# Normed input rows of chunks 5 to 9 go through DRAM and are turned by VectorE instead of TensorE, in a two-layer hybrid encoder

**Trace summary.** One profiled execution on the slowest core, in us unless ns is written; L12 is line 12 of the kernel. 1 busy time (PEld: TensorE's weight loads), 2 busy tenths in 40 slices (PEclk: granted clock), 3 DMA queues, 4 the chain that ended last, 5 costly groups with the idle time before them and its releaser, 6 DMA issues.

```text
span 2248.9 us, 32444 instructions
## 1 busy us (share of the span) xinstructions
PE 2214.5 (98%) x12450; PEld 1577.5 (70%) x12450; DVE 1243.2 (55%) x2409; ACT 614.0 (27%) x1415; POOL 563.8 (25%) x660
## 2 busy tenths in 40 slices
PE   8999999999999999999999999999999999999998
PEld 6557578874446888877775575888744468877786
DVE  3555467587766445555236554665877654555442
ACT  3221233474332111111132212334743311111111
POOL 1103454154311111111111044541442121111111
PEclk9999999999999999999999999999999999999999
DMA  4002122633657988878540021335346589878883
GB/s 159 21 20 74 58 94 94 155 123 118 196 173 291 340 297 290 283 271 288 144 133 22 24 71 56 107 107 125 113 149 197 182 284 348 286 269 298 292 290 75
DMA packets 179541, 388.84 MB, mean 173 GB/s; under 512 B 12182, under 2 KB 63898, under 8 KB 179387
## 3 DMA queue, kind: packets, MB, share of 16 engines
q1 hardware_dynamic: 162042, 344.68, 44.6%
q0 software_dynamic: 15264, 41.95, 7.5%
q10 hardware_dynamic: 2080, 0.13, 0.1%
HBM read 329.77 MB, written 56.96 MB: 172 GB/s over the span
## 4 chain that ended last, share of the span: by engine, by line
PE 89%; DVE 7%; ACT 2%; DMA 1%; issue 1%; POOL 0%; SPq 0%; DVEq 0%; ACTq 0%; POOLq 0%
PE ps L1993 86%; DVE TMP L1804 1%; PE ps L2012 1%; DVE HT L1935 1%; DVE HT L1359 1%; ACT SCR L1137 1%; DVE SCR L1359 1%; DVE SCR L1809 1%; DMA HT<-h_sample,idxs 1%; DVE TMP L1809 0%; PE ps L2045 0%; DVE TMP L1359 0%; DVE small L1692 0%; DMA MID<-w_in 0%; ACT RING L1137 0%
## 5 line engine op out<-in xcount | busy, mean ns | idle before, releaser
L1993 PE MATMUL ps<-MID,HT 128*128 128x512 f32 (+3 forms) x2560 | 682.8, 491 | 4.1 <-DVE HT L1359 2.1
L1993 PEld LDWEIGHTS ps<-HT,MID 128*128 128x128 f32 x4096 | 554.4, 190 | 16.8 <-issue 15.4
L1993 PE MATMUL ps<-HT,MID 128*128 128x160 f32 (+1 forms) x4096 | 557.8, 298 | 1.4 <-DVE HT L1359 1.3
L1993 PEld LDWEIGHTS ps<-MID,HT 128*128 128x128 f32 (+1 forms) x2560 | 299.5, 157 | 286.4 <-issue 245.7
L1993 PE MATMUL ps<-RING,HT 128*128 128x256 f32 (+2 forms) x1760 | 387.3, 389 | 0.0
L1993 PEld LDWEIGHTS ps<-RING,HT 128*128 128x128 f32 (+1 forms) x1760 | 313.0, 190 | 58.8 <-issue 16.3
L1993 PE MATMUL ps<-HT,RING 128*128 128x512 f32 (+1 forms) x960 | 349.7, 522 | 0.0
L1993 PEld LDWEIGHTS ps<-HT,RING 128*128 128x128 f32 x960 | 180.2, 190 | 153.3 <-issue 145.2
L1935 DVE STREAM_TRANSPOSE HT<-HT 32x256 f32<-32x256 f32 x576 | 251.0, 436 | 18.4
L1368 DVE SCALAR_TENSOR_TENSOR HT<-HT,ps 128x160 f32<-128x160 f32 (+1 forms) x128 | 40.9, 319 | 396.7 <-ACT HT L1321 394.8
L931 POOL DMA_INDIRECT y_prompt<-SCR,idxp x32 | 50.3, 1573 | 583.8 <-ACT SCR L1331 542.9
(11 more groups left out here) (285 smaller groups left out, 2099.5 us busy)
## 6 DMA issues: line engine op xcount, KB each, us to landing
MID<-w_gate SPq DMA_DIRECT2D x32, 2048.0 KB, 8.9
MID<-w_up SPq DMA_DIRECT2D x32, 2048.0 KB, 14.9
MID<-w_down SPq DMA_DIRECT2D x32, 2048.0 KB
RING<-w_in SPq DMA_DIRECT2D x20, 1024.0 KB, 5.3
SCR<-cs_rows SPq DMA_DIRECT2D x20, 1024.0 KB, 5.2
p_rows<-SCR SPq DMA_DIRECT2D x12, 768.0 KB
HT<-p_rows SPq DMA_DIRECT2D x48, 192.0 KB, 3.6
y_sample<-RING SPq DMA_DIRECT2D x16, 512.0 KB, 4.5
```

The costliest lines, as they stand in the source:

```text
L1993: return pe.matmul(out, a, b, start=start, stop=stop)
```

**Old kernel.**

- median of 3 runs: 2247.63 us (2246.94 to 2248.57)
- the profiled execution: 2250.38 us, of which the span is 2248.9 us
- PE busy: 2214.5 us, 98% of the span
- DVE, ACT, POOL busy: 1243.2, 614.0, 563.8 us
- first stage, layer 0 and 1: ends at 60.26 and 1179.75 us of the span

**Task.**

```python
for l in range(DEPTH):                                   # DEPTH = 2
    h = _rmsnorm(x, mix_norm[l])
    aq, ak, av, sz, sxbc, sdt, mq, mk, mv, mo, mi, mf = jnp.split(h @ w_in[l], offsets, axis=-1)
    ya = _window_attention(...)      # 4 heads, 2 kv heads, window 128, q and k rms-normed
    yb = _ssd_mixer(...)             # conv, silu, bidirectional SSD scan
    yc = _mlstm_mixer(...)           # bidirectional mLSTM scan
    x = x + jnp.concatenate([ya, yb, yc], axis=-1) @ w_out[l]
    x = x + _expert_choice_ffn(_rmsnorm(x, ffn_norm[l]), ...)   # 16 experts, top-k tokens each
def _rmsnorm(x, g):
    return x * lax.rsqrt(jnp.mean(x * x, -1, keepdims=True) + 1e-6) * g
```

**Change tried.**

1. `XB = 5`: chunks 0 to 4 keep the path over PE, in both layers. For chunks 5 to 9 DVE multiplies the rows by their factor and by the gains (`weigh_x`, four scalar_tensor_tensor of 128 by 256) into one of three buffers `XP`; SP stores 512 KB to DRAM (`x_store`), waits for the landing, and issues four loads of 128 KB, one for each 32 partitions (`x_blocks`); DVE turns 32 by 32 blocks of all 1024 columns at once into `hT` (`turn_x`). SP's order is store 5, then for each c: store c+1, loads of c. Store c+1 waits for its landing before the loads of c are issued. The third weigh ahead waits for the turn three before it.
2. The gains are needed along a row: PE spreads them by 8 matmuls (`spread_gains`, banks 3 and 7), ACT copies them to SBUF (`GAINS`) behind square 1. In layer 1 this is PE's first work, in layer 0 it follows turn_x(0).
3. ACT's order becomes: squares 2, 3, scale 2, squares 4, 5, evac 0, scale 4, then square c with evac c-5.
4. Layer 0 begins with a memset of zeros and four matmuls of 384 columns on them (`run_idle`), before the wait for the constants.
5. Attention: ACT makes `attn_product` for all n; `ml_output(9)` moves from n = 3 to n = 4; PE's `turn_p` of the next chunk stands later in its iteration (n = 1 and n = 8), and the wait for the affinities comes one k-step of the projection later.

The core of the diff (left out: the shifted counts of `scratch_stored` and `par_loaded`, which follow from the new DMAs):

```diff
+XB = 5
+X_STORED = 16 * (NC - XB)
+def ht_at(c):
+    return 2 * c + 2 if c < XB else XB + c + 1
...
+        IDLE = TMP[:, D:D + 3 * P]
+        GAINS = TMP[:, 0:D]
+        XP = [Z[:, 0:4, 256:512], Z[:, 4:8, 256:512], XSF[:, 3328:4352].rearrange("p (b w) -> p b w", b=4)]
...
+    def x_store(c):
+        sp.wait_ge(scaled_odd, 2 + c - XB + 1)
+        sp.dma_start(xnr[(c - XB) * P:(c - XB + 1) * P, :].rearrange("t (b w) -> t b w", b=4), XP[c % 3]).then_inc(scratch_stored, 16)
+        sp.wait_ge(scratch_stored, 16 * (c - XB + 1))
+    def x_blocks(c):
+        if c >= XB + 2:
+            sp.wait_ge(ht_copied, ht_at(c - 2))
+        rows = xnr[(c - XB) * P:(c - XB + 1) * P, :]
+        for b in range(4):
+            sp.dma_start(XN[c][32 * b:32 * b + 32, :].rearrange("p (a w) -> p a w", a=4),
+                         rows[:, 256 * b:256 * (b + 1)].rearrange("(a j) w -> j a w", a=4)).then_inc([par_loaded, cst_loaded][c % 2], 16)
+    x_store(XB)
+    for c in range(XB, NC):
+        if c + 1 < NC:
+            x_store(c + 1)
+        x_blocks(c)
...
-    for c in range(2, NC):
+    act.wait_ge(ht_made, 1 if layer else 3)
+    link(act.copy(GAINS[:, 0:512], ps[:, 3, :]))
+    link(act.copy(GAINS[:, 512:1024], ps[:, 7, :]), softplus_exp)
+    square(2)
+    square(3)
+    scale_x(2)
+    square(4)
+    square(5)
+    evac(0)
+    scale_x(4)
+    for c in range(6, NC):
         square(c)
-        if c % 2 == 0:
-            scale_x(c)
-        if c >= 3:
-            evac(c - 3)
+        evac(c - 5)
+    evac(NC - 5)
+    evac(NC - 4)
...
-        if n == 0:
-            attn_product(6)
+        if n + 6 < NC:
+            attn_product(n + 6)
...
+    def weigh_x(c):
+        if c == XB:
+            dve.wait_ge(softplus_exp, 1)
+        dve.wait_ge(rooted, c + 1)
+        if c >= XB + 3:
+            dve.wait_ge(scratch_stored, 16 * (c - 2 - XB))
+        x, g = XN[c].rearrange("p (k b i) -> p k b i", b=4, i=32), GAINS.rearrange("p (k b i) -> p k b i", b=4, i=32)
+        for b in range(4):
+            out = XP[c % 3][:, b, :].rearrange("p (k i) -> p k i", i=32)
+            link(dve.scalar_tensor_tensor(out=out, in0=x[:, :, b, :], scalar=rs[:, c:c + 1], in1=g[:, :, b, :],
+                                          op0=ALU.mult, op1=ALU.mult), scaled_odd if b == 3 else dve_chain, wait=b == 3)
+    def turn_x(c):
+        base = seen["blocks"][c % 2]
+        dve.wait_ge([par_loaded, cst_loaded][c % 2], base + 64 * ((c - XB - (c - XB) % 2) // 2 + 1))
+        link(dve.transpose(hT[:, :, c * P:(c + 1) * P].rearrange("p k (a j) -> p a k j", a=4),
+                           XN[c].rearrange("p (a k i) -> p a k i", a=4, k=KD)), ht_copied)
     keep_ht(0)
-    for c in range(1, NC):
+    for c in range(1, XB):
         if c % 2 == 1:
             scale_x(c)
         keep_ht(c)
         if c == 3:
+            weigh_x(XB)
             scale_first()
+            weigh_x(XB + 1)
+    weigh_x(XB + 2)
+    for c in range(XB, NC):
+        turn_x(c)
+        if c + 3 < NC:
+            weigh_x(c + 3)
...
-        if n < 7:
-            dve.wait_ge(sq_made, n + 1)
-        else:
-            attn_product(n)
+        dve.wait_ge(sq_made, n + 1)
...
         if n == 3:
             ml_gate(NC - 2)
+        if n == 4:
             ml_output(NC - 1)
...
+    def run_idle(n):
+        for _ in range(n):
+            mm(ps[:, 3, 0:3 * P], IDLE[:, 0:P], IDLE)
+    if layer == 0:
+        pe.wait_ge(first_scaled, 1)
+        run_idle(4)
...
+    def spread_gains():
+        pe.wait_ge(par_loaded, seen["par"])
+        for k in range(KD):
+            last = mm(ps[:, 3 + 4 * (k // 4), k % 4 * P:(k % 4 + 1) * P], pr("gmix")[:, k:k + 1].to_broadcast([P, P]), ident)
+        last.then_inc(ht_made, 1)
+    if layer > 0:
+        spread_gains()
     turn_x(0)
+    if layer == 0:
+        spread_gains()
...
-    for c in range(2, NC):
+    for c in range(2, XB):
         turn_x(c)
         if c > 2 or layer == 0:
             unit(c - 1)
-    unit(NC - 1)
+    for c in range(XB - 1, NC):
+        unit(c)
...
-        out_proj(n, 0, 2 if n > 1 else 4, 5)
-        if n + 1 in BY_ROWS:
-            turn_p(n + 1, 0)
+        out_proj(n, 0, 2 if n > 1 else 4, 6)
         if n < 2:
             scores(n + 2, 1)
         if n + 1 in BY_ROWS:
+            turn_p(n + 1, 0)
             turn_p(n + 1, 1)
-        out_proj(n, 0, 5, 6)
+        out_proj(n, 0, 6, 7)
         if n + 1 in BY_ROWS:
             turn_p(n + 1, 2)
-        out_proj(n, 0, 6, 7)
-        if n + 1 in BY_ROWS:
             turn_p(n + 1, 3)
         out_proj(n, 0, 7, 8)
...
-    out_proj(n, 0, 3, 4)
+    out_proj(n, 0, 3, 5)
     pe.wait_ge(aff_made, NC - NP)
     for j in range(4):
         last = pe.transpose(ps[:, 5, j * P:(j + 1) * P], AFTM[:, j], ident)
     last.then_inc(aff_turned, 1)
-    out_proj(n, 0, 4, 5)
```

More of the change, by code:

```diff
@@ L171, in program @@
         yrr = nc.dram_tensor("y_rows", (T, 512), F32, kind="Internal").ap()
+        xnr = nc.dram_tensor("x_norm_rows", ((NC - XB) * P, D), F32, kind="Internal").ap()
         mrr = nc.dram_tensor("m_rows", (8 * NC, P), F32, kind="Internal").ap()
@@ L512, in counts @@
         def counts(layer):
-            return {"x": 16 * layer, "scatter": 16 * E * layer, "halves": 16 * (E + 1) * layer,
+            return {"x": 16 * layer, "par": 16 * (layer + 1) + 64 * len(range(XB + 1, NC, 2)) * layer,
+                    "blocks": [16 * (layer + 1) + 64 * len(range(XB + 1, NC, 2)) * layer, 16 + 64 * len(range(XB, NC, 2)) * layer], "scatter": 16 * E * layer, "halves": 16 * (E + 1) * layer,
                     "gather": [16 * layer * len(range(j, E, 3)) for j in range(3)],
@@ L611, in m_load @@
                                      bass.AP(tensor=mrr.tensor, offset=c * 8 * P, ap=[[0, P], [1, 8 * P]])).then_inc(rows_loaded[c % 3], 16)
-                    sp.wait_ge(scratch_stored, 48)
+                    sp.wait_ge(scratch_stored, X_STORED + 48)
                     sp.wait_ge(state_made, len(STEPS))
@@ L631, in _ @@
                                 sp.dma_start(yrr[h * P:(h + NC // 2) * P, :].rearrange("(c t) w -> t c w", t=P), XS[:, h:h + NC // 2]).then_inc(scratch_stored, 16)
-                            sp.wait_ge(scratch_stored, 80)
+                            sp.wait_ge(scratch_stored, X_STORED + 80)
                             for b in range(4):
@@ L659, in move_p @@
                         sp.dma_start(rows, PSCF[n % 2]).then_inc(scratch_stored, 16)
-                        sp.wait_ge(scratch_stored, 80 + 16 * (n - 2))
+                        sp.wait_ge(scratch_stored, X_STORED + 80 + 16 * (n - 2))
                         if n >= 4:
@@ L1026, in _ @@
                     square(1)
-                    for c in range(2, NC):
+                    act.wait_ge(ht_made, 1 if layer else 3)
[9 more added lines that the diff above has]
+                    for c in range(6, NC):
                         square(c)
-                        if c % 2 == 0:
-                            scale_x(c)
-                        if c >= 3:
-                            evac(c - 3)
+                        evac(c - 5)
+                    evac(NC - 5)
+                    evac(NC - 4)
                     for u in range(NC - 3, NC):
                         evac(u)
-                    act.wait_ge(par_loaded, 16 * (layer + 1))
+                    act.wait_ge(par_loaded, seen["par"])
                     link(act.activation(NEGA, pr("alog"), ACT.Exp), softplus_exp)
@@ L1374, in quarter @@
                         return ps[:, b, :].rearrange("p (k t) -> p k t", k=4)
-                    dve.wait_ge(par_loaded, 16 * (layer + 1))
+                    if layer == 0:
+                        link(dve.memset(IDLE, 0.0), first_scaled)
+                    dve.wait_ge(par_loaded, seen["par"])
                     def scale_x(c):
@@ L1383, in keep_ht @@
                         for j in range(2):
-                            dve.wait_ge(ht_made, 2 * c + j + 1)
+                            dve.wait_ge(ht_made, 2 * c + j + (1 if layer == 0 and c == 0 else 2))
                             tt(hT[:, 4 * j:4 * j + 4, c * P:(c + 1) * P], quarter(4 + 2 * (c % 2) + j), wide(pr("gmix")[:, 4 * j:4 * j + 4], P),
@@ L1415, in _ @@
                     tt(SPE, SPV, SPT, ALU.max, softplus_in)
-                    dve.wait_ge(softplus_exp, 2)
+                    dve.wait_ge(softplus_exp, 3)
                     ts(SPT, SPE, 2.0, None, ALU.add)
@@ L1518, in _ @@
                     silu(5)
-                    dve.wait_ge(scratch_stored, 48)
+                    dve.wait_ge(scratch_stored, X_STORED + 48)
                     link(dve.memset(PREV[:, 0, 0, :], 0.0))
@@ L1678, in attn_shift @@
                             else:
-                                dve.wait_ge(scratch_stored, 80 + 16 * (n - 4))
+                                dve.wait_ge(scratch_stored, X_STORED + 80 + 16 * (n - 4))
                         b = 6 if j and (n < 2 or n >= 4) else 4
@@ L2010, in turn_x @@
```

(8 more changed lines are left out.)

4 lines of the change are left out of this document (removed).

**After the run.** Run time stayed within half a per cent, up by 0.34%.

The changed kernel took 2256.44 us (median of 6 runs, 2253.53 to 2259.38) where the kernel before took 2248.1 (6 runs): a ratio of 1.0034, 95% interval 1.0025 to 1.0044. So it is slower by 0.3 to 0.4%. My likeliest case was no change, 2249.1; the result is in the class that I had given 0.25. Its median is 0.4 us past the upper end of my range; the ratio 1.0034 on the 2247.63 that I had for the kernel before is 2255.3, just inside. That the range reaches so far is luck: its upper end was the price of rival (b), stores over 6 us apart, and they stood 5.4 apart.

The account below looks back on a forecast made before the run. PE, busy for 98% of the span, was taken as the bound. Terms +1.5 (layer 0), +3.8 (layer 1) and -3.8 (attention) made 2250.38 into 2251.9 profiled, less 2.75 for the median: 2249.1; range 2238 to 2256.

Parts of the forecast that it names:

- My likeliest case: Whole kernel: no measurable change, 2249.1 us, between 2243.1 and 2252.1; chance 0.47.
- rival (b): First stage: a store behind loads takes its full 4.9 us, period 6.6, total 2256; chance 0.15.
- Spread of gains: PE's eight matmuls, about 1.7 us: nothing in layer 0, hidden by the wait for chunk 5 in layer 1.
- The zeros: Start of layer 0: of 3 us about 1 is left, unit 1 starting near 18 instead of 18.96.
- Chain, layer 0: Chunks 5 to 9 through DRAM in layer 0: stage ends at 61.8, 1.5 us later than 60.26.
- The period of 5.5: SP's time per chunk in the first stage: 1.73 issue plus 3.75 store wait, against PE's 3.97.
- Chain, layer 1: Chunks 5 to 9 in layer 1, first store behind ring loads: stage ends at 1183.5, 3.8 us later.
- Attention, 3.8: Attention in both layers: PE's waits shrink by 1.9 us each, 3.8 in all, bounds 2.4 and 5.6.
- Rival (d): Attention gives nothing, ml_output only moving the late wait by one iteration: 2252.9; chance 0.10 shared with rival (c).
- rival (c): PE's clock drops behind gaps, slowing units 8 and 9: up to 1.5 us per layer, 2252; 0.10 with Rival (d).
- From profiled to median: Whole kernel: the median of runs stands 2.75 us below the profiled execution, so 2251.9 becomes 2249.1.
- Rival (a): First stage: the chain keeps pace, period 4.6; at best -13.2 us, 2234, half way 2241; chance 0.28 from half way on.

Follow-up runs that it names:

- Kernel 12: kernel 9 with the copies of the spread gains made by VectorE instead of ScalarE: 2236.69 us, ratio 0.9948.
- experiment 3: The kernel before with only the zeros and the four matmuls on them at the start of layer 0: 2248.48 us, ratio 0.9999.
- experiment 6: The changed kernel with the third ring load and the one-hot load issued behind the rows' last load: 2253.55 us, ratio 1.0022.
- experiment 7: The changed kernel with each of a chunk's four loads writing 256 columns of all 128 partitions instead of 32 partitions: 2254.36 us, ratio 1.0029.
- experiments 11: The changed kernel itself, unchanged, run again: 2256.53 us (5 runs), ratio 1.0039.
- experiment 2: The changed kernel with its attention edits put back, leaving rows through DRAM and early zeros: 2259.2 us, ratio 1.0051.
- 5: The changed kernel with six matmuls of 384 columns on constants between units 4 and 5: 2253.84 us, ratio 1.0025.
- experiment 1: The kernel before with the change's attention edits alone: 2244.37 us, ratio 0.9984.
- kernel 9: kernel 8 with chunk 5 back on PE, so that four chunks go through DRAM: 2239.36 us, ratio 0.9966.
- kernel 8: The changed kernel with SP's wait moved ahead of the next store's issue and VectorE weighing one chunk more ahead: 2243.55 us, ratio 0.998.
- kernels 4: The changed kernel with SP's wait for store c moved to just ahead of the issue of store c+1: 2247.07 us, ratio 0.9991.

**Where the prediction held and where it missed, step by step.**

- **PE's costs** (unit 3.97, turn 0.83): right. Kernel 12 shows them free of the chain: units 4 to 9 in 23.45 = 6 x 3.9.
- **Spread of gains, "nothing" in layer 0**: missed. PE's part is hidden, but the two copies on ScalarE (0.59 and 0.58) push turn 2 back by 1.0. I had listed them in the queue ahead of turn 2 and taken the wait for a limit of the kernel, not for a price of the change. In layer 1 the spread took 1.9 us on PE (1.7): turn 0 came 5.7 us behind the layer's first load, where it was 3.8 before, and unit 1 kept 1.8 of it (13.65 against 11.82). That it cost nothing more there, because the first store waits for the ring loads in any case, is argued and not tested.
- **The zeros, 1 of 3 us left**: by the trace 1.6 at unit 1 (17.35 against 18.96). By the medians of experiment 3 nothing that shows.
- **Chain, layer 0, 61.8**: measured 62.58. Weigh 1.67 (1.7) and ready at 25.06 (25.8). The step that failed is "store 5 at 25.9, landed 28.8", a store on a free queue: the next was issued 4.5 us behind it instead of 2.9. The second ring load, issued at 8.5, landed only at 28.1, and without the loads ahead of it experiment 6 has 3.3. The rest is as forecast: chunk 5 turned at 38.25 (37.4), three periods 16.4 (16.5), chunk 8 turned at 54.65 (53.9).
- **The period of 5.5**: right, 5.4; a store behind loads waited 3.3 to 3.6 (3.75, bounds 2.9 and 4.9). Rival (b) is out. By the Trainium skill, page "SBUF — State Buffer", section "Door 1: The DMA port swizzle", 32 consecutive partitions reach 8 of 16 ports, and from its 436 GB/s I had worked out 4.1 as an estimate. The trace says less, and experiment 7 finds the rule's direction in the loads' own landing (2.8 to 2.2), not in the store's.
- **Chain, layer 1, +3.8**: measured +6.5. Counted from the layer's first load, chunk 5 was turned 1.3 us later than forecast (38.5 against 37.2), with ring loads that landed 1.2 later; chunk 8 another 1.3 later, since its turn could begin only 5.9 us behind the first of its loads (1170.55 to 1176.47) where I had 4.3. It was 5.9 and 6.1 in the profiles of experiments 11 and 2 too, and 4.5, 4.5 and 4.0 in those of 5, 6 and 7. One thing goes with it in all six: in the three late ones a packet of the queue that the profile calls "instruction" (0.02 MB) moved between the first of these loads and the turn, and in the changed kernel the fourth load landed 4.5 us after its issue; in the other three none moved there, and in 5 that load landed in 3.1. No run varies this alone, so the cause stays open.
- **Attention, 3.8**: experiment 1 says 4.3 by the medians, 3.6 by the ratio. The pieces: 0.91 became 0.30 (0.6 won, 0.5 forecast), 1.43 went whole, 0.52 went and 0.84 came at the rounds' end, -0.3, a little outside my bound of -0.2. Rival (d) is out.
- **The clock, rival (c), 0.10 shared**: it came, in both layers. Mostly hidden, as I had argued; but in one of the two profiles of the changed kernel it also fell on the last two units, as I had priced it (1.7, up to 1.5 forecast).
- **From profiled to median**: the step of most weight. I subtracted 2.75 because the one profiled execution of before stood so far above its median. The changed kernel's median stands 2.4 above its first profile. So my sum of 2251.9 missed the profiled 2254.01 by 2.1, and the median by 7.3, of which 5.2 come from a difference that was the place of single executions in their scatter.
- **Rival (a)** is out. With the wait moved the chain does keep pace, but not by the rival's way, stores that land in 2.9 behind loads: transfers take longer there and lie side by side. That SP waits for store c+1 before it issues the loads of c stood in my sum as given; what it cost, 10 us, I had not asked.

**What to carry to other kernels.**

Where an engine's work is moved to a path through DRAM, write down its two numbers, the latency of the first piece and the period, and compare each with what it must keep up with. A queue that waits for landing n+1 before it issues the loads of n pays the round trip in each period, though nothing needs it: here one wait moved by a line was worth 10 us, more than twice what attention gained. If the period fits and the first piece is late, give the first pieces back to the old engine. And turn a profiled time into a median only with several executions on both sides.

**What the runs showed that I had not expected.**

- The same idle of PE leads to the lower clock in one execution and not in the next (2.82 us, then full speed; 2.76 us, then 0.55 to 0.60). In the profile of experiment 2 a gap of 2.98 us at the same place was followed by full speed as well. Whether this makes the times of such kernels scatter isn't shown: six runs of the changed kernel span 5.9 us, but the six of kernel 9, whose units 4 to 9 run without a gap, span 6.3.
- 512 KB out and 512 KB in for each chunk, a store and the loads of the chunk before it in transfer together, kept a pace of 3.7 to 4.0 us in layer 0 of kernel 8, while a load of 128 KB landed 3.6 us after its issue instead of 2.9 (medians of that stage). Overlap lengthens each transfer and shortens the chain.
- Work on zeros ahead of the data does not hold the clock by itself: in kernels 4 and 9, which have it, turn 2 and unit 1 behind the wait for ScalarE took 1.55 and 5.32, and 1.97 and 4.84, instead of 1.09 and 4.05.
